# Shared values projected weight-stationary, and the normalised inputs' high halves moved to ScalarE

## The edit

The value projection becomes two ordinary items like the keys (`pair_item`), and its result, tokens on the free axis, is turned back on TensorE. The turns of the pooling rows, shared keys and shared values go to banks of `ab` (used for attention scores elsewhere) and sit inside items of projections instead of having `acc` items of their own. In the residual phases of the pooling, memory and dilated output projections and of the first feed-forward, and for the dilated queries' input, ScalarE writes the high halves of `xs`, and VectorE only the low ones; in the last value block the first eight tiles of the dilated queries' input are split while the block is running. The column statistics for the shared K/V are gone.

```diff
-    ("win", 16, 8), ("grp", 4, 8), ("ut", 0, 2), ("wout", 16, 8),
+    ("win", 16, 8), ("grp", 4, 8), ("wout", 16, 8),
-    ("ksh", 4, 2), ("vsh", 4, 2), ("kt", 0, 2),
+    ("ksh", 4, 2), ("vsh", 4, 2),
...
             if name == "vsh":
-                return kcols(a["w_v_shared"], 4 * i, 4, 0, 512)
+                return pair_block(a["w_v_shared"], i // 2, i % 2)
...
# ScalarE
+            def side_copy(k, out):
+
+                eng.wait_ge(side_turned, k + 1)
+                rows, width = out.shape
+                nc.scalar.copy(out, ab[0:rows, 0:2, :].rearrange("p b c -> p (b c)")[:, 0:width]).then_inc(side_free, 1)
...
+            def high_tiles(gen, m0, g=None):
+
+                if g is not None:
+                    eng.wait_ge(acc_free, g + 1)
+                for m in (m0, m0 + 1):
+                    c = gain_column(gen, m)
+                    nc.scalar.activation(xs[:, m, 0, :], x[:, m, :], ACT.Copy, scale=gains[:, c:c + 1]).then_inc(xs_high, 1)
+
+            def high_items(gen, l):
+
+                for i in range(4):
+                    upto(N0[f"mo{l}"] + min(i + 3, 5))
+                    for j in range(2):
+                        high_tiles(gen, 4 * i + 2 * j, G0[f"mo{l}"] + 2 * i + j)
...
             upto(N0["ksh"] + 2)
-            root(STAT["kv"], T, 3)
+            root(STAT["kv"])
+            upto(N0["vsh"] + 3)
+            side_copy(SIDE["kt"], stage)
+            side_copy(SIDE["kt"] + 1, stage2[0:TS, 0:MEMD])
             upto(N0["dq"] + 1)
...
+            for m in range(0, DC, 2):
+                if m % 8 == 0:
+                    eng.wait_ge(half_used, 2 * (N0["vsh"] + 3 + m // 8))
+                high_tiles("mix1", m)
...
# TensorE
+            def side_turn(k, parts):
+
+                if k:
+                    eng.wait_ge(side_free, k)
+                for rows, j, n, src in parts:
+                    last = nc.tensor.transpose(ab[0:rows, j // 4, (j % 4) * P:(j % 4) * P + n],
+                                               src, ident[0:src.shape[0], 0:src.shape[0]])
+                last.then_inc(side_turned, 1)
...
-            value_phase("vsh", True)
-            eng.wait_ge(acc_free, G0["ksh"] + 2)
-            turn_item(G0["kt"], [(P, 4 * c + h, P, KT[:, h, c * P:(c + 1) * P]) for c in range(2) for h in range(KVH)])
-            turn_item(G0["kt"] + 1, [(TS, h, P, KT[:, h, TP:T]) for h in range(KVH)])
...
+            pair_item(N0["vsh"], G0["vsh"], 2, xtile)
+            pair_item(N0["vsh"] + 2, G0["vsh"] + 1, 2, xtile, halves=keys)
...
# VectorE
+            def low_tiles(gen, m0):
+
+                for m in (m0, m0 + 1):
+                    c = GAIN["kv"][0] + m if gen == "kv" else GAIN[gen[:-1]][int(gen[-1])] + m
+                    eng.wait_ge(xs_high, XS0[gen] + m + 1)
+                    v.scalar_tensor_tensor(out=xs[:, m, 1, :], in0=x[:, m, :], scalar=gains[:, c:c + 1],
+                                           in1=xs[:, m, 0, :].bitcast(F32), op0=ALU.mult, op1=ALU.subtract).then_inc(xs_ready, 1)
...
                         block_used(N0[f"mo{l}"] + i, half=1 + j)
-                        add_x(G0[f"mo{l}"] + 2 * i + j, 4 * i + 2 * j, GAIN["ffn"][l])
+                        add_x(G0[f"mo{l}"] + 2 * i + j, 4 * i + 2 * j)
+                        if i + j:
+                            low_tiles(f"ffn{l}", 4 * i + 2 * j - 2)
+                low_tiles(f"ffn{l}", DC - 2)
```

More of the change, by code:

```diff
@@ L109 @@
 XHI = {"memkv0": 0, "mix0": 1}
+XS0 = {"memq0": 0, "ffn0": 16, "kv": 32, "mix1": 48, "memq1": 64, "ffn1": 80}
+SIDE = {"ut": 0, "kt": 2, "vt": 4}
 STAT = {"mem": 1, "mix0": 2, "memq0": 3, "ffn0": 4, "kv": 5, "memq1": 6, "ffn1": 7, "final": 8}
@@ L189, in trunk @@
         gain_rows = att[:, 2048:2304]
-        Vsm = att[0:TS, 2304:2816]
+        VT = att[:, 2048:2048 + 4 * T].rearrange("p (h t) -> p h t", h=KVH)
         S = tmp[:, 0:1152]
@@ L205, in trunk @@
         sq = sb("sq", [P, 2, T])
+        Vsm = sq[0:TS, :, :].rearrange("p m t -> p (m t)")[:, 0:MEMD]
         sq_flat = sq[:, :, :].rearrange("p m t -> p (m t)")
@@ L220, in trunk @@
         xs_ready = sem("xs_ready")
+        xs_high = sem("xs_high")
         h_ready = sem("h_ready")
@@ L240, in trunk @@
         out_done = sem("out_done")
+        side_turned, side_free = sem("side_turned"), sem("side_free")
         vs_done = sem("vs_done")
@@ L461, in copy_item, with gain_column @@
                 nc.scalar.copy(out, in_).then_inc(acc_free, 1)
+            def gain_column(gen, m):
+                return GAIN["kv"][0] + m if gen == "kv" else GAIN[gen[:-1]][int(gen[-1])] + m
+            def high_tiles(gen, m0, g=None):
[9 more added lines that the diff above has]
+                        high_tiles(gen, 4 * i + 2 * j, G0[f"mo{l}"] + 2 * i + j)
             def memory_keys_turned(l, b):
@@ L471, in memory_queries @@
                 n = N0[f"mq{l}"]
+                memory_keys_turned(l, 0)
                 upto(n + 2)
-                memory_keys_turned(l, 0)
                 memory_keys_turned(l, 1)
@@ L598, in _ @@
                     last.then_inc(acc_free, 1)
+            for j in range(8):
+                upto(N0["wout"] + 2 * j + 3)
+                high_tiles("memq0", 2 * j, G0["wout"] + j)
             memory_queries(0)
             mem_attention(0)
+            high_items("ffn0", 0)
             ffn(0)
+            for q in range(4):
+                upto(N0["f0d2"] + 3 * q + 4)
+                for j in range(2):
+                    high_tiles("kv", 4 * q + 2 * j, G0["f0d2"] + 2 * q + j)
             upto(N0["ksh"] + 2)
-            root(STAT["kv"], T, 3)
+            root(STAT["kv"])
+            upto(N0["vsh"] + 3)
+            side_copy(SIDE["kt"], stage)
+            side_copy(SIDE["kt"] + 1, stage2[0:TS, 0:MEMD])
             upto(N0["dq"] + 1)
[L605 to L609, removed]
+            for m in range(0, DC, 2):
+                if m % 8 == 0:
+                    eng.wait_ge(half_used, 2 * (N0["vsh"] + 3 + m // 8))
+                high_tiles("mix1", m)
             dil = [(S[:, 0:768], S[:, 0:768], 0, 4), (S[:, 768:1152], S[:, 768:1152], 1, 5)]
@@ L613, in _ @@
                     upto(N0["dq"] + 6 * hp + j + 2)
+                    if hp == 0 and j == 1:
+                        side_copy(SIDE["vt"], V.rearrange("p c k -> p (c k)"))
+                        side_copy(SIDE["vt"] + 1, Vsm)
                     if hp and j in (0, 2):
@@ L646, in _ @@
             dil_samples_exp(1)
+            for j in range(8):
+                upto(N0["do"] + j + 2)
+                high_tiles("memq1", 2 * j, G0["do"] + j)
             memory_queries(1)
             mem_attention(1)
+            high_items("ffn1", 1)
             ffn(1)
@@ L910, in dil_scores @@
                 eng.wait_ge(acc_free, G0["dq"] + 3 * (h // 2) + 3)
-                if h:
+                if h == 0:
+                    eng.wait_ge(side_free, SIDE["vt"] + 2)
+                else:
                     eng.wait_ge(s_free, h)
@@ L1050, in _, with new_rows @@
                 quad_item(N0["grp"] + gi, G0["grp"] + 2 * gi, 1, lambda k, gi=gi: htile(4 * gi + k), h_wait(2 * gi))
-            for j in range(2):
-                turn_item(G0["ut"] + j, [(23, m, P, ut[:, 8 * j + m, :]) for m in range(8)])
-            pair_phase("wout", 8, 2, htile, h_wait(H0["z"]))
+            def new_rows(j):
+                return [(23, m, P, ut[:, 8 * j + m, :]) for m in range(8)]
+            for j in range(8):
+                pair_item(N0["wout"] + 2 * j, G0["wout"] + j, 2, htile, h_wait(H0["z"]) if j == 0 else None,
+                          halves={0: lambda: side_turn(SIDE["ut"], new_rows(0)), 1: lambda: side_turn(SIDE["ut"] + 1, new_rows(1))}
+                          if j == 0 else None)
             def ffn(l):
@@ L1081, in _, with turn_shared, turn_shared_samples @@
             mem_layer(0)
-            pair_phase("ksh", 2, 2, xtile, xs_wait("kv"), after_first=lambda: statistics(STAT["kv"], T, 3))
-            value_phase("vsh", True)
-            eng.wait_ge(acc_free, G0["ksh"] + 2)
-            turn_item(G0["kt"], [(P, 4 * c + h, P, KT[:, h, c * P:(c + 1) * P]) for c in range(2) for h in range(KVH)])
-            turn_item(G0["kt"] + 1, [(TS, h, P, KT[:, h, TP:T]) for h in range(KVH)])
+            pair_phase("ksh", 2, 2, xtile, xs_wait("kv"), after_first=lambda: statistics(STAT["kv"]))
+            def turn_shared(k, of, g):
+                eng.wait_ge(acc_free, g + 2)
+                side_turn(SIDE[k], [(P, 4 * c + h, P, of[:, h, c * P:(c + 1) * P]) for c in range(2) for h in range(KVH)])
+            def turn_shared_samples(k, of):
+                side_turn(SIDE[k] + 1, [(TS, h, P, of[:, h, TP:T]) for h in range(KVH)])
+            keys = {0: lambda: turn_shared("kt", KT, G0["ksh"]), 1: lambda: turn_shared_samples("kt", KT)}
+            values = {0: lambda: turn_shared("vt", VT, G0["vsh"]), 2: lambda: turn_shared_samples("vt", VT)}
+            pair_item(N0["vsh"], G0["vsh"], 2, xtile)
```

(69 more changed lines are left out.)

## The program it belongs to

```python
for l in range(DEPTH):
    if l == N_A_LAYERS:                              # before layer 1
        hkv = _rmsnorm(x, norm_kv)
        k_new = (hkv @ w_k_shared)                   # 2048 -> 4 heads x 128
        v_new = (hkv @ w_v_shared)
    h = _rmsnorm(x, norm_mix[l])
    if l < N_A_LAYERS:
        x = x + _pool_mix(u_ext, ...) @ pool_w_out[l]      # u = h @ pool_w_in
    else:
        x = x + _dilated_mix(h, dil_w_q[j], dil_w_o[j], attend)
    x = x + _mem_attend(_rmsnorm(x, norm_mem_q[l]), mem_k[l], mem_v[l], mem_w_q[l], mem_w_o[l])
    x = x + _swiglu(_rmsnorm(x, norm_ffn[l]), ffn_w_gate[l], ffn_w_up[l], ffn_w_down[l])
```

## The kernel as it stood

| | |
|---|---|
| median of 3 runs | 2418.01 us (2417.91 to 2422.77) |
| profiled execution, its span | 2418.72 us, 2416.6 us |
| TensorE (PE) busy | 2339.6 us, 97% |
| VectorE (DVE) busy | 1404.7 us, 58% |
| ScalarE (ACT) busy | 844.7 us, 35% |
| granted TensorE clock | 0.99 of full speed |
| low half of one weight block, DVE L1131 | 2295 ns, x372 |
| high half of one weight block, ACT L431 | 1914 ns, x372 |
| waits of PE for DVE x L1178, whole span | 12.4 us in 6 |
| waits of PE from 1150 to 1300 us | L1131 1.7, L1573 1.6, L1567 0.8, ACT L461 0.7 us |
| wait of PE for DVE tmp L1198, the pooling rows | 1.8 us, once |
| column statistics of the shared keys, PE L789 | 0.96 us on the chain |

### Profiler output for the unedited kernel

How to read it: one execution, slowest core, us unless ns; L and a number is a source line. 1 busy time by engine, 2 the same in 40 slices (tenths; PEclk the granted TensorE clock), 3 DMA queues, 4 the chain that set the end, 5 groups by cost and what they waited for, 6 DMA issues and landing times.

```text
span 2416.6 us, 44100 instructions
## 1 busy us (share of the span) xinstructions
PE 2339.6 (97%) x19112; PEld 2288.0 (95%) x19112; DVE 1404.7 (58%) x1409; ACT 844.7 (35%) x633; POOL 167.4 (7%) x179
## 2 busy tenths in 40 slices
PE   7999998999999999999999988989999999999998
PEld 6999997999999999999979986979999999999998
DVE  7578667655445554455846772885554455545554
ACT  6433333333333333333323332423333333333332
POOL 0000212100000000000201012230000000000003
PEclk9999999999999999999999998999999999999999
DMA  7555664455565555555545465545555555555553
GB/s 237 201 189 172 223 206 161 147 183 174 177 188 175 177 184 178 176 186 177 178 142 183 158 213 177 191 157 174 174 176 186 178 177 186 176 175 186 177 176 122
DMA packets 374161, 433.22 MB, mean 179 GB/s; under 512 B 7936, under 2 KB 340048, under 8 KB 373534
## 3 DMA queue, kind: packets, MB, share of 16 engines
q1 hardware_dynamic: 363790, 397.50, 50.4%
q0 software_dynamic: 9552, 33.68, 4.0%
q10 hardware_dynamic: 720, 0.58, 0.1%
HBM read 426.21 MB, written 6.45 MB: 179 GB/s over the span
## 4 chain that ended last, share of the span: by engine, by line
PE 91%; DVE 5%; DMA 2%; DVEq 1%; ACT 1%; issue 1%; POOL 0%; ACTq 0%
PE acc L678 28%; PE acc L680 28%; PE acc L679 28%; DVE wlo L1131 1%; PE acc L756 1%; PE acc L757 1%; PE acc L758 1%; DVE xs L1172 1%; DVE xs L1169 1%; DMA raw<-in_pool_w_out 1%; PE acc L768 1%; DMA xs_flat<-in_cache_win_v 0%; DMA raw<-in_mem_w_k 0%; PE ab L914 0%; PE ab L973 0%
## 5 line engine op out<-in xcount | busy, mean ns | idle before, releaser
L1131 DVE TENSOR_TENSOR wlo<-raw,whi 128x2048 fp32r<-128x2048 f32 x372 | 852.6, 2295 | 522.8 <-ACT whi L431 502.1
L431 ACT ACTIVATE whi<-raw 128x2048 fp32r<-128x2048 f32 x372 | 711.1, 1914 | 1104.0 <-DMA raw<-in_ffn_w_up 334.1
L678 PE MATMUL acc<-xs,whi 128*128 128x264 f32 (+1 forms) x3712 | 1063.7, 287 | 8.7 <-DVE x L1178 5.3
L680 PE MATMUL acc<-xs,wlo 128*128 128x264 f32 (+1 forms) x3712 | 1056.0, 284 | 0.0
L679 PE MATMUL acc<-xs,whi 128*128 128x264 f32 (+1 forms) x3712 | 1055.4, 284 | 0.0
L678 PEld LDWEIGHTS acc<-xs,whi 128*128 128x128 f32 x3712 | 698.6, 188 | 10.0 <-DVE x L1178 5.7
L680 PEld LDWEIGHTS acc<-xs,wlo 128*128 128x128 f32 x3712 | 702.4, 189 | 0.0
L679 PEld LDWEIGHTS acc<-xs,whi 128*128 128x128 f32 x3712 | 700.0, 189 | 0.2
L678 PE MATMUL acc<-hA,whi 128*128 128x264 f32 (+1 forms) x1216 | 348.5, 287 | 13.8 <-DVE x L1178 7.2
L680 PE MATMUL acc<-hA,wlo 128*128 128x264 f32 (+1 forms) x1216 | 346.9, 285 | 0.0
L679 PE MATMUL acc<-hA,whi 128*128 128x264 f32 (+1 forms) x1216 | 346.3, 285 | 0.0
(11 more groups left out here) (246 smaller groups left out, 1358.4 us busy)
## 6 DMA issues: line engine op xcount, KB each, us to landing
raw<-in_ffn_w_gate SPq DMA_DIRECT2D x88, 1024.0 KB, 5.0
raw<-in_ffn_w_up SPq DMA_DIRECT2D x88, 1024.0 KB, 5.0
raw<-in_ffn_w_down SPq DMA_DIRECT2D x88, 1024.0 KB, 5.3
raw<-in_dil_w_q SPq DMA_DIRECT2D x24, 1024.0 KB, 5.0
raw<-in_pool_w_in SPq DMA_DIRECT2D x16, 1024.0 KB, 5.3
raw<-in_pool_w_out SPq DMA_DIRECT2D x16, 1024.0 KB, 5.3
raw<-in_mem_w_v SPq DMA_DIRECT2D x8, 1024.0 KB, 7.9
raw<-in_mem_w_k SPq DMA_DIRECT2D x8, 1024.0 KB, 5.1
```

The source lines that it names most:

```text
L431: nc.scalar.activation(whi[:, n % NSPLIT, :], raw[:, n % NSPLIT, :], ACT.Copy).then_inc(hi_ready, 1)
L678: mm(out, w_hi, hi_, start=first, stop=False)
L680: return mm(out, w_lo, hi_, start=False, stop=last)
L1131: v.tensor_tensor(wlo[:, n % NSPLIT, :], raw[:, n % NSPLIT, :], whi[:, n % NSPLIT, :].bitcast(F32), ALU.subtract).then_inc(lo_ready, 1)
```

## Forecast, written ahead of the run

The prediction took TensorE, busy 97% of the span, to bound the kernel. Its terms, 15 + 14 + 2.5, made 31.5 us, giving about 2386 us, range 2377 to 2400.

## Timing with the edit

The edit saved 0.84% of the run time.

The change takes 2398.56 us (2396.78 to 2400.32, 4 runs) against 2417.96 us before (2417.49 to 2422.77): 0.9916 of the time, 95% interval 0.9903 to 0.9930, or 19.4 us less. The profiled execution took 2396.78 us.

A forecast was written before the change was run, and what follows sets the result against it.

The forecast's parts named there:

- The shared values: Value projection through first query item: weight-stationary matmuls, an earlier input split, fewer waits and no column statistics save about 15 us.
- The count of matmuls: Value projection: 192 ordinary matmuls, 23.2 us, replace 144 wide ones, 33.7 us, 10.5 less; 12 more transposes cost perhaps 1.5.
- the waits around it: Around the first query item: waits for empty banks, 1.6 us, next low half, 1.7, and key evacuation, 0.8, mostly go.
- a term of about 3 us: First query item, 1267 to 1283 us: about 3 us was VectorE's split coming tile by tile, which can be hidden.
- beginning the split inside the last value block: End of the value projection: starting the next input's split there hides about 3 us of VectorE's tile-by-tile splitting.
- The memory output projections: Once per layer: without high halves VectorE's turn falls from 4.07 to about 2.5 us; some 7 us each, 14 us together.
- the predicted 2.5 us: Memory output projections: VectorE's time per turn without the high halves, making 8 x 2.5 + 4.6 = 24.6 us.
- Some waits on ScalarE: Memory output projections: an unsized deduction from the 14 us, because ScalarE interleaves weight splits.
- The remainder: Pooling rows turned inside the output projection, and the dilated output projection: 2.5 us in the sum.
- the dilated output projection gains about 1: Dilated layer's output projection: it becomes about 1 us shorter.
- The prediction's way to a slower kernel: Four residual phases: ScalarE's in-order queue delays VectorE's sums some 6 us each and eats the value gain; 2425 us, slower 0.03.
- TensorE's wait of 1.8 us for the pooling rows: Pooling output projection: turning the pooling rows inside it removes TensorE's 1.8 us wait for their evacuation.

## Review

### Why the prediction was right, and where its terms were too large

The kernel became faster, as forecast, by 19.4 us and not 31.5, so that 2398.56 us lies at the upper end of the range of 2377 to 2400 us, 1.4 us inside. The main cause of the gain is the form of the value projection: the stretch from the shared keys to the first attention scores fell from 101.10 to 87.74 us, and with that form alone undone it was 101.43 us and the kernel took 2409.07 us. The second cause is the high halves' move to ScalarE in the two memory output projections, 5.3 and 5.5 us; with that alone undone the kernel took 2408.24 us, and the two stretches were 4.6 and 3.6 us longer than in the change.

*The shared values, predicted about 15 us, measured 13.4.* The count of matmuls held: 192 ordinary ones at 0.121 us in place of 144 wide ones over 33.7 us. So did the waits around them, which went. What failed is a term of about 3 us for VectorE's split of the next input, said to come tile by tile and to be hidden by "beginning the split inside the last value block". Most of it was counted twice. In the kernel before, TensorE's waits from 1225 to 1285 us name no tile of the split:

```profile
PE acc L678 <- DVE wlo L1131: 1.7, 1, 1.7
PE acc L768 <- DVE kv_flat L1573: 1.6, 1, 1.6
PE acc L756 <- DVE kv_flat L1567: 0.8, 1, 0.8
PE acc L678 <- ACT att L461: 0.7, 1, 0.7
```

The 16 us of the first query item, from 1267 to 1283 us, hold 13.5 us of matmuls, and their 2.5 us of idle time are parts of these waits: 0.96 us of L1131, which VectorE comes to only behind the split, 0.90 of L1573 and 0.66 of L461. The waits for L1131 and L1573 the prediction adds once more, as waits. Without the term of 3 us its sum is 14.1. What an early start is worth was measured: with the split begun only after the value phase the stretch grew by 1.7 us and the kernel took 2398.60 us, the change's own time. The early start is late by ScalarE's program: before the first high half it waits for the turned sample keys (copied at 1241.6 us) and then splits two weight blocks, and TensorE waits 1.65 us for the first low half all the same.

*The memory output projections, predicted 14 us, measured 10.8 by the traces.* That VectorE set the pace, and that it lost the high halves' share, was right: sums came at 2.92 us in place of 4.07 while nothing else stood in the way. The term was mis-sized. From the first sum to the one that the feed-forward waits for there are six turns, which at the predicted 2.5 us, with two weight halves of 2.3, make 19.6 us; the first of the two projections took 23.09. The first three turns went at TensorE's pace, 2.92 us, some 1.3 us more in all. "Some waits on ScalarE" were named and not counted: ScalarE held a weight split that landed at 407.6 us ahead of high halves whose input had been summed by 406, and VectorE idled 1.1 us. The second weight half took 3.4 us and not 2.3. In the second projection part of the gain is clock: behind the hole ahead of the feed-forward the kernel before ran its matmuls 0.22 us apart from 1626.5 to 1629.4 us, and the change ran all at 0.12; from that sum to the statistics it took 6.9 us against 8.4. In the first projection both kernels had such a stretch, and both took 8.4 us.

*The remainder, predicted 2.5 us (its two items, 1.8 and about 1, add to 2.8), measured a loss in one item and a gain in the other.* The step that failed is "the dilated output projection gains about 1". It lost 3.5 us, 54.69 to 58.15. One turn of VectorE there was 6.27 us before, over TensorE's 5.8, so that less work on VectorE seemed a gain; but TensorE, which works from items ahead, hadn't waited for its sums in that projection. The new program makes a ring over two engines, sum 0.63, input high halves 0.93, weight high half 1.81, weight low half 2.29, input low halves 0.81, 6.5 us per item, and after two items TensorE runs at the ring's pace. Letting ScalarE split the weight block first, with every other engine's instructions as they were, brought the projection to 54.70 us and the kernel to 2394.66. The Trainium skill, "PSUM — Partial Sum Buffer", section "Engine vs sequencer instructions", says that the queues of ScalarE and VectorE are strictly first in, first out; the traces agree, since an order alone was worth 3.5 us. The prediction's way to a slower kernel, 2425 us, was near this mechanism: high halves that stand in ScalarE's queue behind weight splits whose blocks land late, at 6 us in each of four residual phases. That form cost VectorE 1.1 us in the first memory output projection; in the dilated one the order was the other way round, the weight split behind high halves that wait for a sum, at 3.5 us.

The other item, TensorE's wait of 1.8 us for the pooling rows, is gone. Between two profiles with the granted clock at 1.00 there, those of the kernel before and of the change, that part of the program is 2.1 us shorter. In four other kernels with the same code up to there the clock fell behind a hole of 2.05 us ahead of it, and there the gain was 1.0 us to nothing.

What stays open: dilated attention, without its output projection, took 177.8 us before and 178.6 after, with waits for cached values from memory in both; why it differs by 0.8 us wasn't tried. And behind holes of about 2 us the clock fell in some executions and not in others, at some 1.7 us each time; how much of the difference of the medians that makes isn't known.

### What to carry to other kernels

When work moves from a busy engine to an idle one, write down the program order of both engines around one item and add up the ring that the waits now close: a sum of 6.5 us against a matmul pace of 5.8 costs time although both engines are half idle, and putting the operation that waits for nothing new first breaks it. A projection with few tokens is best costed by matmuls and by the banks that it holds: here, put back alone, the wide form cost 10 us in matmuls and 4 us in waits for banks. What an engine's turn takes beyond the pace counts only from where the bounding engine in fact waits, so read its waits, not the other's busy time. And idle time read off as a stretch's length less its matmuls is the same time that the table of waits lists: count it once.

### What the runs showed of the hardware

Behind a hole of 3.15 us in the first memory output projection of the kernel before, TensorE ran 17 matmuls of 264 columns 0.22 us apart, the lower of its two levels (1.2 GHz; the granted clock there is 0.54), and then went back to 0.12 us, 2.4 GHz: 17 x 0.1, some 1.7 us that no table of waits lists. It did the same behind the next hole, of 2.62 us. Only the second of these cost time: behind the first, VectorE ran on without idle time, and TensorE had to wait for its next sum in any case. The Trainium skill, "Perfetto Trace Analysis", section "Matmul Optimizations", holds that matmuls should run back to back in batches since the engine scales its power with its use; this agrees. Over the first projection as a whole the granted clock was 0.91 before and 0.95 in the change, over the second 0.91 and 1.00.

Shorter holes did it in some executions and not in others. The hole ahead of the feed-forward, 2.07 to 2.10 us, stands twice in each of the profiles of the change and of three kernels made from it (with the values put back, ScalarE's order turned, or the second split late); the granted clock over the next 4.4 us was 0.61 to 0.68 in four of the eight cases and 1.00 in four. Behind the 2.05 us hole at 227 us it fell in four profiles of six. What decides was not tried.

VectorE and GpSimd both lost time where they ran side by side, though not in every instruction. With ScalarE's weight split put first in the dilated output projection, GpSimd's square of two new tiles starts together with VectorE's low half of a weight block and takes 3.05 us, against 1.07 in the change, while that low half keeps its 2.3 us. The low halves of two input tiles that follow, beside the end of the square and GpSimd's next sum, took 2.76 us, against 0.89 in the change. GpSimd was busy for 27 us of 50 there, against 17 in the change. What the two engines share was not tried.
